# MLP token columns in four groups of 268 in four PSUM banks per output, for three groups of 358 in three banks

**Profiler page.** The page is one execution under the profiler, slowest core; times in us unless marked ns, Lnnn a source line. Parts: engine busy times, 40 slices in busy tenths (PEclk is TensorE's granted clock), DMA queues, the critical chain, the costliest instruction groups (busy, mean ns, idle before and its releaser), DMA issues. The chain is left out here.

```text
span 2681.8 us, 35958 instructions
## 1 busy us (share of the span) xinstructions
PE 2570.8 (96%) x15690; PEld 2465.3 (92%) x15690; DVE 1060.1 (40%) x1234; ACT 565.7 (21%) x930; POOL 67.6 (3%) x56
## 2 busy tenths in 40 slices
PE   6899989999999999999999999899999999999998
PEld 6896769899999999999999987679899999999998
DVE  5235842433333333335523325643433333333433
ACT  5334832211011111103300112212211111101111
POOL 0001420000000000000000000000000000000000
PEclk8997989999999999999999989979999999999999
DMA  8412002110111111111311230141111111111101
GB/s 170 140 32 82 1 4 98 48 48 31 47 47 47 39 39 47 47 47 33 112 48 32 72 123 32 40 145 48 48 33 46 47 47 47 36 42 47 47 31 65
DMA packets 119524, 149.77 MB, mean 56 GB/s; under 512 B 23625, under 2 KB 94325, under 8 KB 119156
## 3 DMA queue, kind: packets, MB, share of 16 engines
q1 hardware_dynamic: 115112, 139.40, 17.0%
q0 software_dynamic: 1488, 8.87, 0.8%
q10 hardware_dynamic: 2844, 0.34, 0.1%
HBM read 122.87 MB, written 27.76 MB: 56 GB/s over the span
## 5 line engine op out<-in xcount | busy, mean ns | idle before, releaser
L1083 DVE TENSOR_TENSOR x<-x,ps 128x1074 f32<-128x1074 f32 x128 | 163.0, 1274 | 485.3 <-PE ps L296 485.1
L290 PE MATMUL ps<-act_hi,w_hi 128*128 128x358 f32 x1536 | 337.0, 328 | 16.5 <-DVE act_lo L1076 16.5
L290 PE MATMUL ps<-h_hi,w_hi 128*128 128x358 f32 x1536 | 338.4, 329 | 0.0
L290 PE MATMUL ps<-act_hi,w_lo 128*128 128x358 f32 x1536 | 335.9, 327 | 0.0
L290 PE MATMUL ps<-h_hi,w_lo 128*128 128x358 f32 x1536 | 335.9, 327 | 0.0
L248 ACT ACTIVATE w_hi<-raw 128x1024 fp32r<-128x1024 f32 x180 | 187.3, 1049 | 679.8 <-PE ps L296 507.2
L276 PE MATMUL ps<-h_hi,w_hi 128*128 128x358 f32 x864 | 296.2, 343 | 11.9 <-DVE w_lo L253 10.5
L290 PEld LDWEIGHTS ps<-act_hi,w_hi 128*128 128x128 f32 x1536 | 265.2, 189 | 21.3 <-DVE act_lo L1076 21.3
L277 PE MATMUL ps<-h_lo,w_hi 128*128 128x358 f32 x864 | 284.2, 329 | 0.0
L296 PE MATMUL ps<-act_lo,w_hi 128*128 128x358 f32 x1536 | 271.6, 325 | 0.0
L290 PEld LDWEIGHTS ps<-h_hi,w_hi 128*128 128x128 f32 x1536 | 266.5, 190 | 1.1 <-issue 1.1
(11 more groups left out here) (298 smaller groups left out, 2625.6 us busy)
## 6 DMA issues: line engine op xcount, KB each, us to landing
raw<-in_mlp_w_up SPq DMA_DIRECT2D x32, 1024.0 KB, 5.5
raw<-in_mlp_w_down SPq DMA_DIRECT2D x32, 1024.0 KB, 5.0
raw<-in_mlstm_w_in SPq DMA_DIRECT2D x12, 1024.0 KB, 5.1
x<-scratch_x SPq DMA_DIRECT2D x16, 537.0 KB, 7.0
scratch_x<-x SPq DMA_DIRECT2D x1, 4296.0 KB, 45.1
scratch_x<-x POOLq DMA_DIRECT2D x1, 4296.0 KB, 13.8
scratch_og<-stage POOLq DMA_DIRECT2D x8, 537.0 KB, 3.0
x_tok<-in_x_prompt SPq DMA_DIRECT2D x8, 512.0 KB, 8.6
```

The lines of the kernel that those rows point to most:

```text
L290: nc.tensor.matmul(ps[:, bank + g, 0:TG], w_block(w, slot, k, kc, cols), hi[:, k, g * TG:g * TG + TG], start=start and i == 0, stop=False)
L1083: nc.vector.tensor_tensor(grp(x[:, o, :]), grp(x[:, o, :]), ps[:, out_banks(n):out_banks(n) + 3, 0:TG], ALU.add).then_inc(out_free, 1)
```

**Old kernel.**

| what | value |
|---|---|
| median of 3 timed runs | 2683.93 us (2683.04 to 2684.35) |
| profiled execution, its own span | 2681.8 us |
| mean granted TensorE clock | 0.970 of full speed |
| PE busy (matmuls) | 2570.8 us, 96%, 15690 instructions |
| PEld busy (weight loads) | 2465.3 us, 92%, 15690 instructions |
| VectorE busy | 1060.1 us, 40% |
| ScalarE busy | 565.7 us, 21% |

**Computes.**

```python
D_MODEL, D_FF = 1024, 4096

def sqrelu_mlp(h, w_up, w_down):
    return jnp.square(jax.nn.relu(h @ w_up)) @ w_down

# in each of the two layers
xp = xp + sqrelu_mlp(rms_norm(xp, norm_mlp[i]), mlp_w_up[i], mlp_w_down[i])
xs = xs + sqrelu_mlp(rms_norm(xs, norm_mlp[i]), mlp_w_up[i], mlp_w_down[i])
```

**Change tried.** The MLP's matmuls take 4 groups of 268 columns (1072) in 4 banks, and its two outputs in flight take banks 0 to 3 and 4 to 7. VectorE and ScalarE read and write 1072 columns in the MLP. The PE waits, once ahead of each MLP, until all earlier outputs have left PSUM, and ahead of the second output of a slice until the norm's sums have been read from banks 6 and 7.

```diff
--- before.py
+++ after.py
+TQ = T // 4
...
+        rstd_q = rstd[:, :, :].rearrange("p g n -> p (g n)")[:, 0:T].rearrange("p (g n) -> p g n", g=4)
...
+        def quarters(ap):
+
+            return ap.rearrange("p (g n) -> p g n", g=4)
+
+        def mlp_banks(o):
+            return 4 * (o % 2)
...
         def pass_hi(slot, k, kc, cols, bank, hi, start):
 
             for i, w in enumerate((w_hi, w_lo)):
-                for g in range(3):
-                    nc.tensor.matmul(ps[:, bank + g, 0:TG], w_block(w, slot, k, kc, cols),
-                                     hi[:, k, g * TG:g * TG + TG], start=start and i == 0, stop=False)
+                for g in range(4):
+                    nc.tensor.matmul(ps[:, bank + g, 0:TQ], w_block(w, slot, k, kc, cols),
+                                     hi[:, k, g * TQ:g * TQ + TQ], start=start and i == 0, stop=False)
 
         def pass_lo(slot, k, kc, cols, bank, lo, stop):
 
-            for g in range(3):
-                last = nc.tensor.matmul(ps[:, bank + g, 0:TG], w_block(w_hi, slot, k, kc, cols),
-                                        lo[:, k, g * TG:g * TG + TG], start=False, stop=stop)
+            for g in range(4):
+                last = nc.tensor.matmul(ps[:, bank + g, 0:TQ], w_block(w_hi, slot, k, kc, cols),
+                                        lo[:, k, g * TQ:g * TQ + TQ], start=False, stop=stop)
             return last
...
-                    nc.scalar.activation(act_hi[:, j, :], relu[j % 2][:, :], ACT.Square).then_inc(up_done, 1)
+                    nc.scalar.activation(act_hi[:, j, 0:T], relu[j % 2][:, 0:T], ACT.Square).then_inc(up_done, 1)
...
-                    nc.vector.scalar_tensor_tensor(out=grp(relu[j % 2][:, :]),
-                                                   in0=ps[:, out_banks(n):out_banks(n) + 3, 0:TG], scalar=0.0,
-                                                   in1=rstd[:, :, :], op0=ALU.max, op1=ALU.mult
+                    nc.vector.scalar_tensor_tensor(out=quarters(relu[j % 2][:, 0:T]),
+                                                   in0=ps[:, mlp_banks(j):mlp_banks(j) + 4, 0:TQ], scalar=0.0,
+                                                   in1=rstd_q, op0=ALU.max, op1=ALU.mult
                                                    ).then_inc(out_free, 1)
...
-                        nc.vector.tensor_tensor(grp(x[:, o, :]), grp(x[:, o, :]),
-                                                ps[:, out_banks(n):out_banks(n) + 3, 0:TG], ALU.add
+                        nc.vector.tensor_tensor(quarters(x[:, o, 0:T]), quarters(x[:, o, 0:T]),
+                                                ps[:, mlp_banks(o):mlp_banks(o) + 4, 0:TQ], ALU.add
                                                 ).then_inc(out_free, 1)
...
                     pe.wait_ge(out_free, i * 12 + (n0 + o - 1))
+                    if o == 1:
+                        pe.wait_ge(norm_ln, 3 * (2 * layer + 1) + 3)
...
-                        pass_hi(slot, k, deep, slice(P * c, P * c + P), out_banks(n0 + o), hi, k == 0)
+                        pass_hi(slot, k, deep, slice(P * c, P * c + P), mlp_banks(o), hi, k == 0)
...
-                        last = pass_lo(slot, k, deep, slice(P * c, P * c + P), out_banks(n0 + o), lo, k == deep - 1)
+                        last = pass_lo(slot, k, deep, slice(P * c, P * c + P), mlp_banks(o), lo, k == deep - 1)
...
                 norm_pe(pe, 1, g)
+            pe.wait_ge(out_free, N_MLP0)
...
                 norm_pe(pe, 3, g)
+            pe.wait_ge(out_free, N_MLP1)
```

More of the change, by code:

```diff
@@ L1071, in mlp_slice_dve @@
                         dve.wait_ge(act_split, i * 4 + (ups + j))
-                    nc.vector.tensor_tensor(relu_sq[:, :], relu[j % 2][:, :], relu[j % 2][:, :], ALU.mult
+                    nc.vector.tensor_tensor(relu_sq[:, 0:T], relu[j % 2][:, 0:T], relu[j % 2][:, 0:T], ALU.mult
                                             ).then_inc(sq_done, 1)
@@ L1075, in mlp_slice_dve @@
                     dve.wait_ge(up_done, i * 4 + (ups + j + 1))
-                    nc.vector.tensor_tensor(act_lo[:, j, :], relu_sq[:, :], act_hi[:, j, :].bitcast(F32),
+                    nc.vector.tensor_tensor(act_lo[:, j, 0:T], relu_sq[:, 0:T], act_hi[:, j, 0:T].bitcast(F32),
                                             ALU.subtract).then_inc(act_split, 1)
```

**Outcome.** Change in run time: +2.1%.

The changed kernel takes 2739.89 us (2737.43 to 2742.9) against 2683.87 us before: a ratio of 1.021 (1.0195 to 1.0224), 56.0 us more. The profiled execution has a span of 2740.9 us, at a granted clock of 0.965 for 0.970.

The account below looks back on a forecast made before the run. TensorE was taken to bound the kernel where the change acts. One priced term, 14.5 ns for each of 3072 more matmuls, gave +45 us and 2728 us, range 2685 to 2755.

Parts of the forecast that it names:

- the price of 3072 more matmuls: TensorE, both MLPs: 16 slices go from 576 to 768 matmuls, 14.5 ns for each of 3072, +45 us.
- the excess over the columns belongs to each matmul: MLP matmuls on TensorE: 15.4 of 164.6 ns is a fixed price; four of 268 columns cost 508 ns, three of 358 cost 494.
- the forecast's own rival: MLP matmuls: excess proportional to columns, so four cost what three did less two columns of 1074; 2681 us, no separate chance.
- The transposes of 128 columns at 110 ns: TensorE transposes: 72 in 8.08 us against 53 ns of columns each, taken to show that small matmuls pay.
- weight loads stay hidden: MLP matmuls on TensorE: the 127 ns pace still hides a weight load at 110 ns.
- the rival in which weight loads surface: MLP matmuls: weight loads show, at 131 ns a matmul say; +93 us, about 2777 us, no separate chance.
- the path and the waits: MLP: added matmuls all on the path, VectorE and ScalarE off it; new waits ahead are for work done earlier.
- the wait for the last up output: TensorE in an MLP slice: the only returning wait, 16.5 us in total, may shrink by a microsecond or two.

**Why the prediction was right in its sum and wrong in its reason.**

The forecast was +45 us, 2728 us, within 2685 to 2755, and slower with a chance of 0.80. The kernel became slower by 56.0 us, 2739.89 us. The sum came near by luck: it rested on one term, the price of 3072 more matmuls, and that term was 18 to 20 us; the larger part, 37.0 us, came from something that the forecast did not have. Two errors of opposite sign, some 26 us too much and 37.0 us too little, cancel in large part.

**The main cause: the loop's instructions are loaded anew in each pass.** Four matmuls in place of three bring the body of the PE's loop over the slices from 1179 to 1564 instructions by my count (768 matmuls, as many weight loads and 28 others). In the first MLP the profile shows 63 further transfers of 16 KB of instructions, nine in each of the seven passes after the first, and at each return 3.4 us of idle PE on average (23.8 us in all) and a stretch at the lower clock. With 32 idle instructions put ahead of the loop and nothing else changed, the transfers and the gaps vanished and the kernel took 2702.92 us: 37.0 us of the 56.0 were this. In turn, the kernel before with a loop body twice as long and its matmuls as they were lost 7.9 us, with 6.8 us of idle time at the returns. The Trainium skill gives the size: by its page "Advanced Engine Details and Errata", section "ISA Cache", TensorE holds 128 KB of instructions in lines of 16 KB, 256 instructions each. By that, eight lines are an estimated 2048 instructions, and 1564 would take seven or eight of them, by where the loop begins. The runs agree in part: 1564 instructions stay loaded in one place, and 2356 did not. That 1564 are loaded again in another place does not follow from the eight lines; the trace has nine transfers in each pass there, one more than eight, and what makes that place bad stays open. The same section of the Trainium skill also says that there are only two lines; a loop of 1564 instructions that ran eight times on 64 transfers for the whole program speaks against that for TensorE.

**Step: the excess over the columns belongs to each matmul.** The forecast took 15.4 ns of the 164.6 ns for a fixed price and so expected 127.1 ns at 268 columns, +14.5 ns for each three matmuls that became four. The trace has 125.3 ns. A slice went from 96.04 to 97.32 us, 1.28 us over 192 such triples: 6.7 ns, less than half. With four groups in the second MLP alone the kernel took 9.4 us more, and with the reload moved away both MLPs together cost 18.1 us (2702.92 for 2684.82). From the two sizes (165.4 ns for 358 columns, 125.3 for 268) one would estimate some 0.45 ns a column and about 6 ns a matmul, so that much of the excess grows with the columns. That was the forecast's own rival (the excess is proportional to the columns, no change, 2681 us), which holds for more than half of the term. The transposes of 128 columns at 110 ns, taken as a witness for the fixed price, were none: by the same estimate 128 columns would take some 63 ns. In the kernel the transposes work on float32 and the MLP's matmuls on float32r; what sets the transposes' pace, no run shows.

**Step: weight loads stay hidden.** Right in its outcome: the pace of 125.3 ns lies under the 131 ns of the rival in which weight loads surface, and the 93 us that the forecast put on that did not come. Whether weight loads have a share in the excess, no run shows.

**Step: the path and the waits.** Right for the old waits: the wait for the last up output went from 16.5 to 15.9 us. Right too for the waits that the change adds for its banks: with the loop moved they are all still there, and none shows among the PE's waits. The one that did come carried a misleading name, VectorE's add into `x`; it vanished with the add and the banks unchanged. What the forecast left out is the loading of instructions: it priced the 3072 more matmuls by their pace alone.

**What to carry to other kernels.**

Count the instructions of a loop body when a change splits its operations: compare the number of instruction transfers on the profile's page before and after, and look at the loop's returns for idle time that is put down to "issue" or to an engine long done. Where only one of two equal loops pays, its place in the program is to be suspected, and a few idle instructions ahead of it are a cheap test and may be the cure. To price a split into smaller matmuls, one size is not enough to tell a fixed price from one that goes by columns.

**What the runs showed of the hardware.**

- A loop of the same 1564 instructions (by my count) was loaded again in every pass in one place of the program (nine transfers of 16 KB each time, four of them within 9 us at the return, where the new idle time lay) and not at all in another; 32 instructions of shift made the difference of 37.0 us.
- With 2.9 us of idle PE at the first return and 3.3 to 3.7 us at the six others, in two gaps each, the granted clock was 0.50 for 6.8 and 3.4 us, with matmuls of 268 columns at 0.90 us for four. With two gaps of some 2.3 us in sum at each return, and matmuls of 358 columns around them, it stayed at 1.00.
- At the lower clock, four matmuls of 268 columns in 0.90 us are some 224 ns each, and 268 columns at 1.2 GHz, one a cycle, would be an estimated 223 ns; at the higher, 125.3 ns stand against an estimated 111.7. The excess over the columns shows at the higher clock alone; what makes it stays open.
